# Output projection and FFN in one block, with another layout of the on-chip memory and earlier FFN weight loads

## What was changed

The two phases become one block, so that each engine goes from its part of the projection into its part of the FFN without a barrier, held by waits of its own instead. The first block of gate and up weights is loaded in the merge, behind `w_out`; only blocks 1 and 2 are left to the projection. The first half of w_down is loaded when all x1 tiles have been written, since its tile now lies over the x1 buffers.

```diff
 (merge, GpSimd)
             for nh in range(2):
                 e.dma_start(out=Wout[:, :, csl(nh)], ...).then_inc(wout_in[nh].sem, 16)
+            load_block(e, 0)
...
     HT_ = Region(arena, 36864, 81920)
-    WD_ = Region(arena, 81920, 126976)
-    SM_ = Region(arena, 126976, 139264)
-    WR_ = Region(arena, 139264, 188416)
-    OB_ = Region(arena, 188416, 194560)
+    SM_ = Region(arena, 81920, 94208)
+    OB_ = Region(arena, 94208, 100352)
+    WD_ = Region(arena, 157952, 203008)
     WO_ = Region(arena, 194560, ARENA_BYTES)
...
-    Wgu = [WR_.take([128, 2, 8, 512], BF16) for _ in range(3)]
+    Wgu = [Region(arena, a, a + 16384).take([128, 2, 8, 512], BF16) for a in (102400, 125184, 141568)]
...
-    def phase_out():
-        S = Region(arena, RA_.start, 139264)
+    def phase_tail():
+        S = Region(arena, RA_.start, 102400)
...
-        x1 = [S.take([128, D], F32) for _ in range(4)]
+        x1 = [Region(arena, 157952 + 4096 * b, 162048 + 4096 * b).take([128, D], F32) for b in range(4)]
...
-        def pool(e):
-            for nb in range(3):
+        def out_pool(e):
+            for nb in range(1, 3):
                 load_block(e, nb)
...
-        with nc.Block() as block:
-            block.tensor(pe)
-            block.scalar(act)
-            block.vector(dve)
-            block.gpsimd(pool)
-            block.sync(sp)
-
-
-    def phase_ffn():
...
-        def pool(e):
+        def ffn_pool(e):
+            e.wait_ge(xn.sem, xn.at(NT - 1))
+            e.wait_ge(rt.sem, rt.at(NT - 1))
+            for b in range(4):
+                e.wait_ge(x1_out[b].sem, 16 * (NT // 4))
             e.dma_start(out=Wd[0], in_=wdv[:, :, csl(0)]).then_inc(wd_in[0].sem, 16)
             for nb in range(3, 2 * NBLK):
                 e.wait_ge(gu_mm.sem, gu_mm.at(("blk", nb - 3)))
...
 (FFN, TensorE, before each gate and up product)
+                        if fc == 0:
+                            e.wait_ge(xt.sem, xt.at(8 * half + 4 * tc2 + 3))
                         if n >= 2:
                             e.wait_ge(h_ok.sem, h_ok.at(n - 2))
+                        else:
+                            e.wait_ge(x1_ok.sem, x1_ok.at(NT - 1))
...
 (FFN, SyncE, before the first reads of x1)
+            e.wait_ge(tr.sem, tr.at(NT - 1))
+            e.wait_ge(rt.sem, rt.at(NT - 1))
             for oi in range(4):
                 load_x1(oi)
...
+        def pe(e):
+            out_pe(e)
+            ffn_pe(e)
 (act, dve, pool and sp likewise)
```

More of the change, by code:

```diff
@@ L1424, in phase_out, with out_sp @@
         xt = sig("o_xt")
-        def pool(e):
-            for nb in range(3):
+        def out_pool(e):
+            for nb in range(1, 3):
                 load_block(e, nb)
-        def sp(e):
+        def out_sp(e):
             e.dma_start(out=g2b, in_=norm2_g.to_broadcast([128, D])).then_inc(g2_in.sem, 16)
@@ L1440, in sp, with out_pe @@
                 e.wait_ge(x1_out[b].sem, 16 * (NT // 4))
-        def pe(e):
+        def out_pe(e):
             def proj(tt):
@@ L1464, in pe, with out_act @@
                 i.then_inc(tr.sem, tr.up(tt))
-        def act(e):
+        def out_act(e):
             def stats(tt):
@@ L1477, in act, with out_dve @@
                 e.activation(out=xn2T[:, :, tsl(tt)], in_=psb(6 + tt % 2), func=AF.Copy).then_inc(xt.sem, xt.up(tt))
-        def dve(e):
+        def out_dve(e):
             def resid(tt):
@@ L1531, in pool, with ffn_pe @@
                     e.dma_start(out=Wd[1], in_=wdv[:, :, csl(1)]).then_inc(wd_in[1].sem, 16)
-        def pe(e):
+        def ffn_pe(e):
             for half in range(2):
@@ L1562, in pe, with ffn_act @@
                         i.then_inc(d_mm.sem, d_mm.up((half, nh, t8)))
-        def act(e):
+        def ffn_act(e):
             for n in range(4 * NFC):
@@ L1569, in act, with ffn_dve @@
                 e.activation(out=sgl[n % 2], in_=ps[2 * (n % 2)], func=AF.Silu).then_inc(sil.sem, sil.up(n))
-        def dve(e):
+        def ffn_dve(e):
             for half in range(2):
@@ L1587, in dve, with ffn_sp @@
                         e.tensor_tensor(out=obuf[oi % 3], in0=ps[4 + oi % 2], in1=x1b[oi % 4], op=ALU.add).then_inc(o_ok.sem, o_ok.up(oi))
-        def sp(e):
+        def ffn_sp(e):
             def load_x1(oi):
@@ L1603, in sp, with act, dve, pool @@
             e.wait_ge(y_out[2].sem, 16 * 10)
+        def pe(e):
+            out_pe(e)
+            ffn_pe(e)
+        def act(e):
+            out_act(e)
+            ffn_act(e)
+        def dve(e):
+            out_dve(e)
+            ffn_dve(e)
+        def pool(e):
+            out_pool(e)
+            ffn_pool(e)
+        def sp(e):
+            out_sp(e)
+            ffn_sp(e)
         with nc.Block() as block:
@@ L1616, in build_pass @@
     phase_merge()
-    phase_out()
-    phase_ffn()
+    phase_tail()
     return nc, {name: s.marks for name, s in sigs.items()}
```

## The program it belongs to

```python
def _rms(x, g, eps=RMS_EPS):
    xf = x.astype(jnp.float32)
    y = xf * lax.rsqrt(jnp.mean(xf * xf, axis=-1, keepdims=True) + eps)
    return (y * g.astype(jnp.float32)).astype(x.dtype)

...
merged = (jax.nn.sigmoid(g_ssm) * (y_ssm @ w_proj_ssm[l])
          + jax.nn.sigmoid(g_att) * (y_att @ w_proj_attn[l]))
x = x + merged @ w_out[l]
h2 = _rms(x, norm2_g[l])
x = x + (jax.nn.silu(h2 @ w_ffn_gate[l]) * (h2 @ w_ffn_up[l])) @ w_ffn_down[l]
```

## Where the time went without the edit

| | before |
|---|---|
| time, median of three runs | 1817.25 us (1815.28 to 1817.32) |
| profiled execution, its own time | 1815.76 us |
| span of its slowest core (core 5) | 1814.0 us |
| merge: 1070 to 1246 us | PE busy 168.66 us, DMA share 0.14 |
| output projection, start: 1247.5 to 1262.5 us | PE busy 10.99 us, DMA share 0.86 |
| output projection, middle: 1262.5 to 1318 us | PE busy 49.03 us, DMA share 1.05, 264 GB/s |
| output projection, end: 1318 to 1345 us | PE busy 8.32 us, DMA share 1.04, 226 GB/s, granted clock 0.67 |
| FFN, start: 1345 to 1470 us | PE busy 123.91 us, DMA share 0.73 |
| transfers, each | x and x1 tiles 512 KB; gate and up blocks 1024 KB; w_down halves 2816 KB |

### One profiled run, no edit

How to read it: one execution, slowest core, us unless ns; L and a number is a source line. 1 busy time by engine, 2 the same in 40 slices (tenths; PEclk the granted TensorE clock), 3 DMA queues, 4 the chain that set the end, 5 groups by cost and what they waited for, 6 DMA issues and landing times. The chain is left out here.

```text
span 1814.0 us, 20324 instructions; the slowest of 8 cores (1807.7 to 1814.0 us)
## 1 busy us (share of the span) xinstructions
PE 1166.1 (64%) x5515; PEld 474.8 (26%) x5515; DVE 950.0 (52%) x1434; ACT 800.8 (44%) x1214; POOL 358.0 (20%) x1056
## 2 busy tenths in 40 slices
PE   2523558622100174556564559998859999999999
PEld 1213224300000010111110114443424444444444
DVE  2887836677998977867664433333522111111111
ACT  3622135568787597879786632222421110011100
POOL 0001020024453544536454300001000000000000
PEclk9766568855555587767766869999979999999999
DMA  7261420000000000000007022004995947335023
GB/s 160 70 93 21 72 72 1 1 0 7 6 1 0 1 1 7 6 7 7 13 7 121 20 45 43 0 1 108 265 198 86 134 66 155 105 47 70 1 70 94
DMA packets 90489, 98.97 MB, mean 55 GB/s; under 512 B 31796, under 2 KB 69720, under 8 KB 90360
## 3 DMA queue, kind: packets, MB, share of 16 engines
q0 software_dynamic: 42384, 41.69, 16.4%
q1 hardware_dynamic: 43680, 55.69, 11.3%
q10 hardware_dynamic: 4312, 0.28, 0.2%
HBM read 116.85 MB, written 21.10 MB: 76 GB/s over the span
## 5 line engine op out<-in xcount | busy, mean ns | idle before, releaser
L1241 DVE TENSOR_SCALAR_CACHE_REDUCE arena<-arena 128x1664 uint8<-128x1664 f32 (+6 forms) x224 | 315.9, 1410 | 109.4 <-POOL arena L1196 81.5
L1125 ACT ACTIVATE arena<-arena 128x1792 int8<-128x1792 f32 (+6 forms) x224 | 304.4, 1360 | 94.4 <-POOL arena L1196 87.2
L1193 POOL TENSOR_SCALAR arena<-arena 128x1 int32<-128x1 f32 x434 | 176.6, 414 | 262.0 <-DVE arena L1241 130.1
L1067 PE MATMUL psall<-arena 64*128 64x512 bf16 (+3 forms) x76 | 39.8, 524 | 268.6 <-ACT arena L1110 267.6
L1579 DVE TENSOR_TENSOR arena<-arena,psall 128x512 bf16<-128x512 f32 x88 | 60.5, 687 | 262.0 <-ACT arena L1569 262.0
L1569 ACT ACTIVATE arena<-psall 128x512 f32<-128x512 f32 x88 | 52.5, 597 | 325.5 <-PE psall L1550 325.5
L1548 PE MATMUL psall<-arena 128*128 128x512 bf16 x704 | 168.0, 382 | 12.2 <-PEq L1501 12.2
L1550 PE MATMUL psall<-arena 128*128 128x512 bf16 x704 | 167.2, 381 | 0.0
L1097 PE MATMUL psall<-arena 128*128 128x512 bf16 x136 | 63.4, 466 | 152.2 <-ACT arena L1132 131.9
L1561 PE MATMUL psall<-arena 128*128 128x512 bf16 x704 | 154.0, 382 | 4.0 <-DVE arena L1579 4.0
L1132 ACT ACTIVATE arena<-psall 128x1024 bf16<-128x1024 f32 x136 | 138.2, 1022 | 14.3 <-PE psall L1089 13.8
(11 more groups left out here) (254 smaller groups left out, 1841.9 us busy)
## 6 DMA issues: line engine op xcount, KB each, us to landing
arena<-x SPq DMA_DIRECT2D x32, 512.0 KB, 10.5
arena<-w_ffn_gate POOLq DMA_DIRECT2D x10, 1024.0 KB, 12.2
arena<-w_ffn_up POOLq DMA_DIRECT2D x10, 1024.0 KB, 18.1
x_scratch<-arena SPq DMA_DIRECT2D x16, 512.0 KB, 14.6
arena<-x_scratch SPq DMA_DIRECT2D x32, 256.0 KB, 3.9
y<-arena SPq DMA_DIRECT2D x32, 256.0 KB, 2.6
arena<-w_ffn_down POOLq DMA_DIRECT2D x2, 2816.0 KB, 30.8
arena<-w_in POOLq DMA_DIRECT2D x4, 1024.0 KB, 15.7
```

What stands on the lines that cost most here:

```text
L1125: e.activation(out=junk_a[ca.n % 2][:, 0:width(qt)], in_=isc[qt], func=AF.Sign, bias=bias, accum_out=cnt[b][:, 1:2]).then_inc(ca.sem, ca.u ...
L1193: e.tensor_scalar(out=drop[b][:, g:g + 1], in0=cnt[b][:, g:g + 1], scalar1=off[g], scalar2=DNF[b][:, g, j:j + 1], op0=ALU.is_lt, op1=ALU.m ...
L1241: e.tensor_scalar(out=junk_d[:, 0:width(qt)], in0=isc[qt], scalar1=thr, scalar2=None, op0=ALU.is_ge, op1=ALU.add, accum_out=cnt[b][:, 0:1] ...
```

## A guess before measuring

The prediction took the transfers, both queues added up, to bound the output projection up to its last tile. Gains of 10 + 12 + 2 = 24 us gave 1793.5 us, between 1787 and 1803.

## Timing with the edit

Faster: a run takes 0.83% less time than it did.

The kernel takes 1799.76 us (median of four runs, 1798.81 to 1807.83) against 1816.51 us before; the ratio is 0.9917 with a 95% interval of 0.9904 to 0.993. That is 16.75 us less. The profiled execution took 1799.13 us; its slowest core (core 3) has a span of 1797.5 us, and the eight spans have a mean of 1793.35 us against 1811.48 us before.

What follows compares the result with a forecast made beforehand.

Steps and rivals of the forecast that it cites:

- the moved block: Output projection: one weight block loaded in the merge takes 15 us off the transfers; 10 us counted, last residual add at 1318.
- the block boundary: Between projection and FFN: the 12.18 us idle, in which x1 writes landed, goes as FFN matmuls follow the last transposes; 12 us.
- faster start of the FFN: FFN start: the first 16 matmuls ran at about 430 ns instead of 215 ns after the idle time; perhaps 2 us back.
- the sum (101 us): Output projection: three FFN blocks 45 us plus x, x1 and the gain 56 us, against 98.5 us from 1247.5 to 1346.
- TensorE's pace: Output projection: matrix engine floor, 1256.2 plus 15 steps of 3.9 us is 1315, so 10 us counted instead of 15.
- The way to the other side: FFN: w_down waits for x1 writes, the fourth weight block arrives late, stall exceeds 24 us, about 1822 us; slower 0.04.

## Afterwards

### Why the forecast was right in its range and wrong in the term of the moved block

The forecast was 1793.5 us, a gain of 24 us: 10 us from the block of FFN weights moved into the merge, 12 us from the block boundary, 2 us from a faster start of the FFN. The kernel takes 1799.76 us instead of 1816.51 us, a gain of 16.75 us, inside the range of 1787 to 1803 us. As means of the eight cores the moved block gave 0.7 us, the boundary 15.6 us and the FFN 2.3 us, so that the range held in part by luck: the boundary gave more than its 12 us, and for another reason than the forecast's. The main cause of the outcome is the boundary between projection and FFN: before, TensorE stood still there for 15.5 us (mean of the eight cores; 12.2 us on the slowest), and now the FFN's matmuls follow the last transposes at once.

**The boundary, forecast at 12 us, was right in size and wrong in its cause.** The forecast put the idle time down to the writes of x1 landing. In the trace of the kernel before, slowest core, SyncE had seen them land and waited a further 8.0 us of the 12.2 us at the barrier, while the last block of FFN weights landed at 1345.4 us and the first FFN matmul began at 1346.1 us. On all eight cores the last weights landed 0.7 to 1.2 us ahead of that matmul. With the barrier put back and only two weight blocks loaded in the projection, beside x, the x1 writes being the same, the idle time was 1.9 us (mean) and the kernel took 0.9918 of the time before. The barrier had waited for the tail of weights that the FFN did not need yet. That a block ends only when GpSimd's transfers have landed is read from these landing times and from this run; no instruction in the trace names it.

**The block moved into the merge, forecast at 10 us, gave the residual adds (x1 = x + product, 16 tiles) 0.7 us.** That is no more than the 0.9 us by which two kernels with the same weights beside x differed. This is the step that failed: the overlap of the two queues was taken for a sum. The forecast took the price of the transfers per MB, added up both queues, found the sum (101 us) near the length of the output projection (98.5 us), and concluded that 15 us less of weights would bring the last x 15 us earlier, cut to 10 us by TensorE's pace. The sum was right and the conclusion was not: which transfer gets the time depends on how the engines divide it. In 10 us of the changed kernel they moved 570 packets of x and x1 and 568 of the weights; before, 587 and 584. While weights are queued, x and x1 get as many packets as the weights and no more: 2.1 MB in 10 us, one tile per 5.0 us. By that pace two blocks (4.2 MB at 0.57 MB in 10 us) last some 74 us, longer than the adds (69.5 us), so the third block only lengthened the weights' tail behind them. The Trainium skill says this of the engines on its page "DMA: Bandwidth & Descriptors", section "Queues, rings and completion order": each engine goes round the queues that it has work for, packet by packet. The equal packet counts here (570 and 568 in 10 us) agree with it, if a packet of the trace is what the Trainium skill calls one, which no run here shows.

The runs show the dose. With three, two, one and no blocks loaded beside x, projection and FFN being one block in all four, the adds took 70.9, 69.5, 63.0 and 57.2 us from the first to the last. The first block taken away gave 1.4 us, the second 6.5 us and the third 5.8 us, because only then does the weight queue run dry before x does: with one block, x and x1 moved 2.11 MB in 10 us while it was under way and 3.26 MB in 10 us after it. With none beside x (both remaining blocks issued after the last residual add) the kernel took 1784.88 us, 0.9847 of the time before, and the adds waited for TensorE, 3.9 us apart. That x's own queue or its four buffers set the pace of some 4.6 us is thereby excluded.

**The two halves of the change were counted as a sum, but they overlap.** With the weights loaded in the projection again and no barrier, the kernel took 0.9919 of the time before; with the barrier back and the weights loaded in the merge, 0.9918; with both, 0.9917. The DMA time that left the projection (15 us by the forecast's price) came out of the weights' tail, which is just what the barrier had waited for.

**The faster FFN start, forecast at 2 us, came to 0.6 us; that the whole FFN gave 2.3 us was luck.** The forecast took the first 16 FFN matmuls to run at half pace, some 430 ns each, after the idle time. The kernel before shows that for eight:

```profile
1346.09 3.57 PE L1548 MATMUL psall<-arena 128*128 128x512 bf16 x8 [12.18 <-PEq L1501]
1349.46 2.80 PE L1550 MATMUL psall<-arena 128*128 128x512 bf16 x8
1352.10 1.89 PE L1548 MATMUL psall<-arena 128*128 128x512 bf16 x8
```

The granted clock was 0.50 (the level of 1.2 GHz) in the first of these rows, 0.65 over the second and 1.00 (2.4 GHz) in the third. In the changed kernel the first eight still took 3.54 us at 0.51, right behind the last transposes, which themselves took 1.01 us for eight, against 0.61 us early in the projection; the next eight took 1.89 us. As a mean of the eight cores the first sixteen took 5.0 us instead of 5.6 us. The other 1.7 us, of which the forecast said nothing, came near the end, in the down products of the second half. Before:

```profile
1732.81 77.82 PE L1561 MATMUL psall<-arena 128*128 128x512 bf16 x352 [2.18 <-DVE arena L1579]
```

and after:

```profile
1717.74 76.13 PE L1561 MATMUL psall<-arena 128*128 128x512 bf16 x352 [1.91 <-DVE arena L1579]
```

Before, TensorE had waited 2.18 us ahead of them, and on all eight cores the granted clock over their first 8 us was 0.79, since it fell to 0.50 for some 3 us (read on the slowest core); after, the wait was 1.9 us and the clock 1.00 on all eight. With the barrier put back the waits were 2.19 to 2.20 us, and five cores showed 0.79 and three 1.00, so the wait alone does not settle it. Why it is shorter in the joined block stays open.

**The way to the other side did not happen.** The forecast's rival was that w_down, held until x1 is written, would delay the next weight block until TensorE stalls. In the changed kernel w_down was issued at 1333.55 us, 1.35 us after the first FFN matmul, and TensorE waited 3.7 us in all in the FFN, before the down products, against 4.0 us in the kernel before.

### What to carry to other kernels

When two queues are busy and a transfer is taken off one of them, do not price it by its bytes alone; ask which queue runs dry first with it and without it. Here the two queues moved equal numbers of packets while both had work, so the block taken off the longer one only shortened its tail. So ask which transfers the next step waits for, and issue the others after them; here, holding the two remaining blocks, which the FFN needed only some 30 us later, took the time from 0.9917 to 0.9847 of that before, some 13 us, while loading one block early, once the two phases were one block, brought nothing that can be measured. At a barrier, look for the transfer that landed last before it, on every queue, ahead of blaming the one that the program waits for by name.

### What the hardware showed that was not expected

Packets of 3.6 KB on the hardware queue and of 1.0 KB on the software queue went through in equal numbers (570 and 568 in 10 us), so that the queue with the larger packets moved 3.6 times the bytes, whether two or three blocks stood in the other one. With the weights gone the hardware queue moved up to 3.26 MB in 10 us, against 2.1 MB beside them. And in the kernel before the barrier at the end of the projection opened only after GpSimd's weight loads had landed: TensorE went on 0.7 to 1.2 us after the last one on all eight cores, though no wait of the program ahead of the barrier names these loads.
